# Hybrid sparse-attention layer: modulation rows ahead of the first scaling, second token group scaled by GpSimd, first weight slabs staged in hT, no index scores for 256 tokens, new query-buffer order

## The chip, the cores and the metric

One Trainium2 chip, all 8 NeuronCores. Each core computes one batch element of the layer on its own, with no traffic between the cores. The metric is the device time of the slowest core, in microseconds, as the median of several executions. The engines are TensorE (PE), VectorE (DVE), ScalarE (ACT), GpSimd (POOL) and SyncE (SP), which here only issues DMAs.

## The reference

One layer for 2048 tokens of width 2048 per core:

```python
mod = jax.nn.silu(c) @ w_ada + b_ada
shift, scale, gate = jnp.split(mod, 3, axis=-1)
h = _rms_norm(x, g_norm) * (1.0 + scale[:, None, :]) + shift[:, None, :]
proj = h @ w_in
...
logits = jnp.einsum('bqhd,bsd->bqhs', qic, k_idx).astype(jnp.float32) * IDX_DIM ** -0.5
score = jnp.einsum('bqh,bqhs->bqs', wc.astype(jnp.float32), jax.nn.relu(logits)) * IDX_HEADS ** -0.5
score = jnp.where(causal[None], score, NEG_INF)
_, sel = lax.top_k(score, top_k)          # top_k = 256
...
y = jnp.concatenate([ya, yb], axis=-1) @ w_out
return x + gate[:, None, :] * y
```

`w_in` holds q, k, v and z of 8 heads whose keys are picked by the index scores (top 256 of all earlier tokens), q, k, v and z of 8 heads whose keys are picked by blocks of 256, and 16 small index heads of width 64. A token with fewer than 256 earlier ones takes every earlier key, whatever its index scores.

## The kernel before

Each engine has its own program (`sp`, `pool`, `act`, `dve`, `pe`), and semaphores order them. `Sem.up` counts an event and `Sem.at` gives the count to wait for.

**Prologue.** `xt` is x transposed in four token groups G of 512 tokens, each 16 tiles of 128 x 512 floats (4 MB). Groups 0 and 3 lie in `xlow` (in RI), group 1 in `xhigh` (the upper half of `hT`), group 2 in RP. For G = 0 and 1 ACT squares the tiles, PE sums them with fp32 matmuls, ACT makes the root (`root`, `sds`), and DVE multiplies every tile by it (`normalize`). The modulation vectors come from 32 rows of 1 MB of `w_ada`: `load_ada(n)` brings row n to `adaw[n % 4]` once `column(n - 4)` is done, and `column(n)` on DVE multiplies the row by silu(c), in `scb`, and sums it to one column of `shraw` (n even) or `scraw` (n odd). `columns(dh)` does two of them and the two small operations that make `Shv` and `Avec` of channel tile dh. ACT then writes `hT[:, dh, ...]` for groups 0 and 1 (`modulate`), and PE runs 8 matmuls for each dh, 4 slabs of index-query weights by 2 groups.

Weights come in slabs of 128 columns (1 MB, fp32). `load(n)` on SP brings both halves of slab n to `stg`, and `cast(n)` on POOL writes bf16. `load(n)` waits for the casts of slab n - 1. All DMAs of this part stand in SP's one queue, in program order.

**Main part.** 17 stretches (`NEXT`, one string each) give an order written out in advance: each letter takes the next step of one stream. H is a quarter of a projection, S and P are scores and values of the 128-token attention tiles, N and C the norms, L one index head's logits for one chunk of up to 512 keys, A half of their sum over heads, T the turning of the output, B a thresholding step. PE, ACT, DVE and POOL all walk through the same list. Index scores are made for two query blocks tb of 128 tokens in each of stretches 0 to 7, block p and then block 15 - p. Block tb needs the keys 0 to 128(tb + 1), so its last chunk has 128, 256, 384 or 512 columns. The result of an L goes through one of three PSUM banks (`ring`), and ACT must empty it (ReLU) before the third next step can use the bank. Each half sum A reads eight ReLU results. The query block lies in `qi[slot]` and its head weights in `dgs[slot]`, slot 0 for tb < 8 and 1 for the others. `DG` loads and builds the next. `R`, `RM`, `B`, `K`, `MT` of stretch p + 1 find each row's threshold and write the mask.

Of the kernel before, what the change touches and what calls it, by code (L numbers as in the profile page):

```python
# [7 lines left out]
F32 = mybir.dt.float32  # L8
# [11 lines left out]
TOPK = 256  # L20
# [31 lines left out]
class Dry:  # L52
# [6 lines left out]
    tensor_copy = tensor_tensor = tensor_scalar = scalar_tensor_tensor = tensor_reduce = reciprocal = affine_select = _op  # L59

# [67 lines left out]
def logits():  # L128

    for p in range(8):  # L130
        for tb in (p, 15 - p):
            for ch in range((tb + 4) // 4):
                for n in range(16):
                    yield p, ("L", tb, ch, n)


def head_sums():

    for p in range(8):
        for tb in (p, 15 - p):  # L140
# [3 lines left out]
            if p < 7:  # L144
                yield p, ("DG", p + 1 if tb == p else 14 - p)
# [49 lines left out]
def out_tile(nt):  # L195
# [116 lines left out]
def build_nc():  # L312
# [35 lines left out]
    with es:  # L348
# [1318 lines left out]
```

## Time and profile before

| | us |
|---|---|
| median of 3 runs | 1924.83 |
| lowest and highest | 1922.68, 2031.25 |
| profiled execution | 1923.89 |
| span of its slowest core (3) | 1922.1 |
| spans of the 8 cores | 1912.1 to 1922.1 |

The profile is of one execution. The span runs from the first to the last instruction of a core. The profiled execution is 1.8 us longer than the span of its slowest core and 0.9 us below the median. Of the span PE is busy 95%, DVE 67%, ACT 61%, POOL 14%. In these rows a matmul's duration has its latency in it, so what it costs a busy PE is the distance from its start to the next one's.

### The profile page before, as it was taken

The numbers are of one execution on the slowest core, as the hardware profiler recorded it, in microseconds if no ns is written. First come the engines' busy times: TensorE is split into PE (matmuls) and PEld (weight loads), VectorE is DVE, ScalarE is ACT, GpSimd is POOL, SyncE is SP. The second block draws the span as 40 slices with busy tenths as digits, with TensorE's granted clock in tenths as the row PEclk, the third lists the DMA queues.
The fourth block names the chain that finished last, engine by engine and source line by source line (L and its number), as shares of the span: only waits on it lengthen the run. The fifth ranks groups of instructions, "written<-read, shape, count | busy, mean of one in ns | idle before, by whom it ended". The sixth has DMA issues, their size and how long they took to land.

```text
span 1922.1 us, 53508 instructions; the slowest of 8 cores (1912.1 to 1922.1 us)
## 1 busy us (share of the span) xinstructions
PE 1820.9 (95%) x18408; PEld 1201.3 (63%) x18408; DVE 1282.7 (67%) x2659; ACT 1175.2 (61%) x2267; POOL 277.9 (14%) x298
## 2 busy tenths in 40 slices
PE   7458999999999999999999999999999999999999
PEld 2113455666676757585848586786886878754444
DVE  2696722568778787889788787667675556664333
ACT  3224438788888788889797756557566566630000
POOL 2101510111111111100010351111011002310000
PEclk9667999999999999999999999999999999999999
DMA  9999231313121312212131324334332214786554
GB/s 276 301 340 332 87 116 51 89 51 92 54 87 56 93 51 53 91 41 87 53 92 45 90 84 132 104 100 135 93 95 67 68 46 129 203 226 163 151 156 138
DMA packets 122152, 226.80 MB, mean 118 GB/s; under 512 B 11554, under 2 KB 69154, under 8 KB 116258
## 3 DMA queue, kind: packets, MB, share of 16 engines
q1 hardware_dynamic: 108452, 202.41, 35.5%
q10 hardware_dynamic: 13440, 20.98, 3.1%
q8 instruction: 157, 2.57, 0.6%
q14 instruction: 103, 0.84, 0.2%
HBM read 198.05 MB, written 25.30 MB: 116 GB/s over the span
## 4 chain that ended last, share of the span: by engine, by line
PE 81%; DMA 7%; DVE 6%; issue 3%; ACT 1%; SPq 1%; POOL 0%; DVEq 0%; ACTq 0%; POOLq 0%
PE ps L1478 23%; PE ps L1482 20%; PE ps L1459 12%; PE ps L1522 6%; PE ps L1498 6%; PE ps L1536 6%; DMA RP<-w_ada_t 4%; PE ps L1377 4%; PE ps L1549 2%; DMA stg<-w_in_s 2%; DVE BMX L1075 1%; PE ps L1488 1%; DMA M<-w_ada_g 1%; DVE M L1302 1%; PE ps L1427 1%
## 5 line engine op out<-in xcount | busy, mean ns | idle before, releaser
L1478 PE MATMUL ps<-W,hT 128*128 128x128 bf16 x8192 | 536.0, 219 | 0.7 <-DVE RP L1220 0.7
L1482 PE MATMUL ps<-hT,W 128*128 128x512 bf16 x2048 | 521.9, 380 | 1.7 <-DVE RP L1220 0.7
L959 ACT ACTIVATE P<-ps,small 128x512 bf16<-128x512 f32 (+3 forms) x640 | 388.1, 622 | 179.8 <-PE ps L1498 173.6
L1478 PEld LDWEIGHTS ps<-W,hT 128*128 128x128 bf16 x8192 | 481.1, 98 | 23.2 <-issue 8.4
L1269 DVE TENSOR_TENSOR P<-P,mask 128x512 bf16<-128x512 bf16 (+1 forms) x320 | 207.4, 663 | 169.0 <-ACT P L959 168.0
L734 POOL CAST W<-stg 128x1024 bf16<-128x1024 f32 x136 | 151.4, 1139 | 1055.7 <-PE ps L1482 502.6
L1302 DVE TENSOR_SCALAR_CACHE_REDUCE M<-RI,small 128x384 uint8<-128x384 f32 (+7 forms) x196 | 282.7, 1474 | 1.2 <-DVE small L1312 0.5
L1482 PEld LDWEIGHTS ps<-hT,W 128*128 128x128 bf16 x2048 | 184.3, 98 | 156.4 <-issue 10.9
L1522 PE MATMUL ps<-RP,P 128*128 128x129 bf16 x2176 | 225.5, 220 | 10.3 <-DVE yt L1282 4.2
L1005 ACT ACTIVATE RI<-ps 128x512 bf16<-128x512 f32 (+3 forms) x426 | 211.3, 531 | 37.0 <-PE ps L1536 35.9
L1498 PE MATMUL ps<-RP 128*128 128x128 bf16 x2176 | 221.3, 219 | 2.0 <-ACT RI L1005 0.6
L1536 PE MATMUL ps<-RI 128*128 128x512 bf16 (+3 forms) x640 | 198.8, 348 | 5.1 <-DVE RI L1139 2.0
L1498 PEld LDWEIGHTS ps<-RP 128*128 128x128 bf16 x2176 | 156.4, 97 | 70.8 <-issue 17.9
L1522 PEld LDWEIGHTS ps<-RP,P 128*128 128x128 bf16 x2176 | 156.7, 98 | 60.3 <-issue 22.5
L1261 DVE TENSOR_TENSOR P<-P,BMX 128x256 bf16<-128x256 bf16 (+2 forms) x252 | 79.6, 346 | 82.2 <-ACT P L959 79.1
L1205 DVE SCALAR_TENSOR_TENSOR RP<-ps,small,sd 128x512 bf16<-128x512 f32 x128 | 95.6, 747 | 44.3 <-ACT sd L981 44.1
L1005 ACT ACTIVATE M<-ps 128x512 bf16<-128x512 f32 (+3 forms) x214 | 107.9, 535 | 22.9 <-PE ps L1536 21.8
L1459 PE MATMUL ps<-hT,RI 128*128 128x512 bf16 x512 | 120.9, 379 | 0.3 <-issue 0.3
L1377 PE MATMUL ps<-hT,W 128*128 128x512 bf16 x256 | 75.7, 460 | 45.5 <-ACT hT L847 45.5
L970 ACT ACTIVATE sqt<-ps 128x512 bf16<-128x512 f32 x128 | 76.8, 600 | 54.9 <-PE ps L1482 49.5
L976 ACT ACTIVATE sd<-ps,small 128x512 f32<-128x512 f32 x128 | 88.3, 690 | 19.7 <-PE ps L1488 13.8
L1282 DVE SCALAR_TENSOR_TENSOR yt<-ps,small,RP 128x128 bf16<-128x128 f32 x256 | 78.0, 347 | 17.4 <-PE ps L1559 3.2
(140 smaller groups left out, 1911.8 us busy)
## 6 DMA issues: line engine op xcount, KB each, us to landing
stg<-w_in_s SPq DMA_DIRECT2D x144, 512.0 KB, 5.1
RP<-w_ada_t SPq DMA_DIRECT2D x32, 1024.0 KB, 10.4
M<-w_ada_g SPq DMA_DIRECT2D x64, 256.0 KB, 3.5
BMX<-x SPq DMA_DIRECT2D x42, 256.0 KB, 4.6
out<-sd ACTq DMA_DIRECT2D x42, 256.0 KB, 4.8
RI<-xt SPq DMA_DIRECT2D x8, 1024.0 KB, 13.1
stg<-w_out SPq DMA_DIRECT2D x16, 512.0 KB, 6.1
M<-w_out SPq DMA_DIRECT2D x16, 512.0 KB, 7.0
```

The costliest lines, as they stand in the source:

```text
L734: e.tensor_copy(out=dst[:, 8 * hf:8 * hf + 8, :], in_=stg[hf][:, :, s0:s1]).then_inc(*p_cast.up(n, hf))
L959: e.activation(out=Pt[k % 4][:, 128 * b0:512], in_=PS[n % 3][:, 128 * b0:512], func=AF.Exp, bias=biasc[:, 16 * h + v:16 * h + v + 1], scal ...
L1005: e.activation(out=rts[nl % 9][:, 0:cw], in_=PS[n % 3][:, 0:cw], func=AF.Relu).then_inc(*a_ring.up(n))
L1269: e.tensor_tensor(out=Pt[k % 4][:, 128 * b0:512], in0=Pt[k % 4][:, 128 * b0:512], in1=maskv[:, mo:mo + 128 * (4 - b0)], op=ALU.mult).then_ ...
L1302: e.tensor_scalar(out=junk[:, c0:c0 + 128 * (tb + 1)], in0=sa, scalar1=r["mid"], scalar2=None, op0=ALU.is_ge, op1=ALU.add, accum_out=r["cn ...
L1377: ins = e.matmul(out=PS[QI_BANK[n]], lhsT=slabs[s][:, dh, :], rhs=hT[:, dh, G * 512:(G + 1) * 512], start=(dh == 0), stop=(dh == 15))
L1459: ins = e.matmul(out=PS[3 + nt % 3], lhsT=y, rhs=wob[:, mh, dc * 512:(dc + 1) * 512], start=(mh == 0), stop=(mh == 15))
L1478: ins = e.matmul(out=bank[:, qh * 128:(qh + 1) * 128], lhsT=hT[:, dh, tb * 128:(tb + 1) * 128], rhs=W[r][:, dh, :], start=(dh == 0), stop= ...
L1482: ins = e.matmul(out=bank, lhsT=W[r][:, dh, :], rhs=hT[:, dh, i * 512:(i + 1) * 512], start=(dh == 0), stop=(dh == 15))
L1498: ins = e.matmul(out=bank[:, b * 128:(b + 1) * 128], lhsT=kT[a % 2][:, (tb - v) * 128:(tb - v + 1) * 128], rhs=qT[a % 2][:, tb * 128:(tb + ...
L1522: ins = e.matmul(out=o_half[b // 2][:, b % 2, 0:129], lhsT=Pt[k % 4][:, b * 128:(b + 1) * 128], rhs=Vv[a % 2][:, 4 * j + b - v, 0:129], st ...
L1536: e.matmul(out=bank[:, 0:cw], lhsT=qi[slot][:, col:col + 128], rhs=(kiT, kiT_hi)[hg % 2][:, ch * 512:ch * 512 + cw], start=True, stop=True ...
```

## The change

- **Loads.** The first four rows of `w_ada` are requested ahead of any weight slab. Slabs 0 to 3 no longer pass through `stg`: each goes in one DMA to a part of `hT` (`early`) that holds nothing yet, with a semaphore of its own, so SP waits for no cast there. `cast(0..3)` reads from `early`, and ACT's `modulate(0, dh)` waits for the cast of the slab that lies where it writes.
- **Columns.** DVE makes columns 0 to 3 before it scales group 0, then columns 4 to 31 without anything between them. The two small operations of each channel tile move to ACT (`columns` in `act`).
- **Group 1** is scaled by POOL, 16 operations after `cast(3)`, in place of DVE.
- **Index scores.** Blocks 0 and 1 have none (`ranked`): their 256 tokens have at most 256 keys, POOL clears their scores to 0, and the causal mask does the rest. That is 32 L, 4 A and 2 DG fewer.
- **Order.** In a stretch the block 15 - p now comes first, and then p. The slots of `qi` and `dgs` go by `SLOT_USERS`, so a query block is requested a stretch or more ahead. All strings but three (12, 13 and 16) are new.

```diff
+def ranked(p):
+    return [tb for tb in (15 - p, p) if 128 * tb >= TOPK]
+SLOT_USERS = ((14, 2, 3, 4, 5, 6, 7), (15, 13, 12, 11, 10, 9, 8))
...
 def logits():
     for p in range(8):
-        for tb in (p, 15 - p):
+        for tb in ranked(p):
...
             if p < 7:
-                yield p, ("DG", p + 1 if tb == p else 14 - p)
+                yield p, ("DG", user_behind(tb))
...
+        early = [hT_t[:, 8192 * i:8192 * (i + 1)].rearrange("p (a t) -> p a t", a=4)[:, :, 0:1024].bitcast(F32) for i in range(4)]
...
-                    if n:
+                    if n > 4:
                         e.wait_ge(*p_cast.at(n - 1, hf))
...
+            for n in range(4):
+                load_ada(n)
             for q in range(4):
-                load(q)
+                e.dma_start(out=early[q], in_=wsl_d[q, :, :].rearrange("p (a t) -> p a t", a=4)).then_inc(*d_we[q].up())
                 load_x(1, q)
-                load_ada(q)
-            for n in range(4, 32):
+                load_ada(4 + q)
+            for n in range(8, 32):
                 load_ada(n)
...
             load_qi(15)
+            load_qi(14)
...  (pool)
+                    if n < 4:
+                        e.wait_ge(*d_we[n].at())
+                        e.tensor_copy(out=slabs[n][:, 8 * hf:8 * hf + 8, :], in_=early[n][:, 2 * hf:2 * hf + 2, :].rearrange("p a (b n) -> p a b n", b=4)).then_inc(*p_cast.up(n, hf))
+                        continue
...
-            for n in range(8):
+            for n in range(4):
+                cast(n)
+            e.wait_ge(*a_x.at("r", 1))
+            for dh in range(16):
+                e.tensor_tensor(out=x_tile(1, dh), in0=x_tile(1, dh), in1=sds[1], op=ALU.mult).then_inc(*p_x.up("xn", 1, dh))
+            for n in range(4, 8):
                 cast(n)
...
-                            if tb >= 2:
+                            if 128 * tb >= TOPK:
+                                e.wait_ge(*a_score.at(tb, tb // 4))
                                 e.wait_ge(*v_top.at("range", tb))
+                            else:
+                                e.memset(a, 0.0).then_inc(*p_top.up("all", tb))
+                                e.wait_ge(*p_top.at("all", tb))
...  (act)
+                if G == 0 and dh % 4 == 0:
+                    e.wait_ge(*p_cast.at(dh // 4, 1))
...
+            def columns(dh):
+                e.wait_ge(*v_ada.at(2 * dh + 1))
+                e.activation(out=Shv[:, dh:dh + 1], in_=shraw[:, dh:dh + 1], func=AF.Identity, bias=bsh[:, dh:dh + 1], scale=1.0).then_inc(*a_mod.up("Sh", dh))
+                e.activation(out=Avec[:, dh:dh + 1], in_=scraw[:, dh:dh + 1], func=AF.Identity, bias=bscg[:, dh:dh + 1],
+                             scale=g2[:, dh:dh + 1]).then_inc(*a_mod.up("A", dh))
             for dh in range(16):
+                columns(dh)
                 modulate(0, dh)
                 modulate(1, dh)
...  (dve)
+            e.wait_ge(*a_mod.at("silub"))
+            for n in range(4):
+                column(n)
             for dh in range(16):
                 normalize(0, dh)
...
-            for dh in range(4):
-                columns(dh)
-            for dh in range(4, 16):
-                for xh in ((2 * dh - 8, 2 * dh - 7) if dh < 8 else (dh,)):
-                    normalize(1, xh)
-                columns(dh)
+            for n in range(4, 32):
+                column(n)
...
-            build_dg(0)
             build_dg(15)
+            build_dg(14)
```

**The start of the program, SP and POOL.** SP's requests behind the constants, before (`stg<-w_in_s` is a weight slab in two halves, `hT<-xt` a quarter of group 1, `RP<-w_ada_t` a modulation row):

```order
10 L597 DMA small<-gains 128x5
11 L576 DMA stg<-w_in_s 128x1024 x2
12 L581 DMA hT<-xt 128x4x512
13 L586 DMA RP<-w_ada_t 128x2048
14 L576 DMA stg<-w_in_s 128x1024 x2
15 L581 DMA hT<-xt 128x4x512
16 L586 DMA RP<-w_ada_t 128x2048
```

and now:

```order
10 L625 DMA small<-gains 128x5
11 L614 DMA RP<-w_ada_t 128x2048 x4
12 L629 DMA hT<-w_in_s 128x4x512
13 L609 DMA hT<-xt 128x4x512
14 L614 DMA RP<-w_ada_t 128x2048
15 L629 DMA hT<-w_in_s 128x4x512
16 L609 DMA hT<-xt 128x4x512
```

POOL in the same place, before and now (`hT<-hT,sd` is the scaling of group 1, `BMX` and `mask` are slabs 4 to 7, `sqt` and `yt` the sums of group 3's squares):

```order
9 L734 CAST W<-stg 128x1024 x8
10 L734 CAST BMX<-stg 128x1024 x4
11 L734 CAST mask<-stg 128x1024 x4
12 L747 TENSOR_TENSOR sqt<-sqt,mask 128x512
13 L747 TENSOR_TENSOR yt<-yt,mask 128x512
```

```order
9 L762 CAST W<-hT 128x1024 x8
10 L776 TENSOR_TENSOR hT<-hT,sd 128x512 x16
11 L766 CAST BMX<-stg 128x1024 x4
12 L766 CAST mask<-stg 128x1024 x4
13 L784 TENSOR_TENSOR sqt<-sqt,mask 128x512
14 L784 TENSOR_TENSOR yt<-yt,mask 128x512
```

The modulation rows stand ahead of the slabs, a slab is one request to `hT`, and 16 operations stand between POOL's casts 3 and 4.

**DVE from its first instruction.** A `column` is `BMX,small<-RP,mask`, the scaling of group 0 is `RI<-RI,sd` and that of group 1 `hT<-hT,sd`. Before, and then now:

```order
1 L1094 TENSOR_SCALAR small<-small 128x16
2 L1068 TENSOR_TENSOR RI<-RI,sd 128x512 x16
3 L1075 SCALAR_TENSOR_TENSOR BMX,small<-RP,mask 128x2048 x2
4 L1103 TENSOR_TENSOR small<-small 128x1
5 L1104 TENSOR_SCALAR small<-small 128x1
...
12 L1075 SCALAR_TENSOR_TENSOR BMX,small<-RP,mask 128x2048 x2
13 L1103 TENSOR_TENSOR small<-small 128x1
14 L1104 TENSOR_SCALAR small<-small 128x1
15 L1068 TENSOR_TENSOR hT<-hT,sd 128x512 x2
16 L1075 SCALAR_TENSOR_TENSOR BMX,small<-RP,mask 128x2048 x2
```

```order
1 L1146 TENSOR_SCALAR small<-small 128x16
2 L1148 TENSOR_TENSOR small<-small 128x16
3 L1126 SCALAR_TENSOR_TENSOR BMX,small<-RP,mask 128x2048 x4
4 L1119 TENSOR_TENSOR RI<-RI,sd 128x512 x16
5 L1126 SCALAR_TENSOR_TENSOR BMX,small<-RP,mask 128x2048 x28
```

Nothing but columns is left behind the scaling of group 0.

**PE at the end of stretch 7**, the last one with index scores (`ps<-RI` 128 x 128 or 128 x 512 is an L, 32 x n an A, `ps<-W,hT` an H, `ps<-RP,P` a P, `ps<-RP` an S, `ps<-cbf_s,yt` a T, `ps<-cbf_s,M` the turning of the mask). Before, where block 8 comes last, and now, where block 7 does:

```order
1895 L1478 MATMUL ps<-W,hT 128x128 x16
1896 L1498 MATMUL ps<-RP 128x128 x3
1897 L1549 MATMUL ps<-RI 32x128 x6
1898 L1549 MATMUL ps<-M,RI 32x128 x2
1899 L1536 MATMUL ps<-RI 128x128 x2
1900 L1522 MATMUL ps<-RP,P 128x129 x2
1901 L1536 MATMUL ps<-RI 128x128 x3
1902 L1522 MATMUL ps<-RP,P 128x129
1903 L1536 MATMUL ps<-RI 128x128 x2
1904 L1559 MATMUL ps<-cbf_s,yt 128x128 x4
1905 L1577 MATMUL ps<-cbf_s,M 128x128 x7
```

```order
1893 L1521 MATMUL ps<-W,hT 128x128 x16
1894 L1565 MATMUL ps<-RP,P 128x129 x4
1895 L1521 MATMUL ps<-W,hT 128x128 x16
1896 L1579 MATMUL ps<-RI 128x512 x2
1897 L1541 MATMUL ps<-RP 128x128
1898 L1565 MATMUL ps<-RP,P 128x129 x3
1899 L1521 MATMUL ps<-W,hT 128x128 x16
1900 L1602 MATMUL ps<-cbf_s,yt 128x128 x4
1901 L1565 MATMUL ps<-RP,P 128x129 x2
```

The last chunk of logits is 512 columns wide instead of 128, and fewer of its L stand behind the last H.

## Rows read from the trace of the kernel before

**Rows 1.** The page: busy time, share of the span and instructions of each engine.

```profile
PE 1820.9 (95%) x18408; PEld 1201.3 (63%) x18408; DVE 1282.7 (67%) x2659; ACT 1175.2 (61%) x2267; POOL 277.9 (14%) x298
```

**Rows 2.** The chain that ended last, first 185 us: start, duration, what.

```profile
55.34 15.53 DMA RP<-w_ada_t
...
143.11 12.69 DMA RP<-w_ada_t
...
155.96 2.31 DVE BMX L1075 x2
...
159.82 23.01 PE ps L1377 x88
```

**Rows 3.** Busy time by windows, core 3: last columns PE clock, DMA share, GB/s.

```profile
20.00:50.00 30.00, 21.56 (x43) 8.92 (x41) 15.50 (x20) 12.84 (x13) 10.81 (x6) 0.85 0.98 309
50.00:60.00 10.00, 5.93 (x8) 2.31 (x8) 4.41 (x6) 1.06 (x2) 4.58 (x3) 0.67 0.69 193
60.00:156.00 96.00, 49.56 (x126) 16.42 (x127) 78.82 (x101) 25.77 (x34) 2.25 (x2) 0.64 0.99 338
```

**Rows 4.** SP's requests, core 3: start, duration, line, copy, count.

```profile
36.23 1.77 SPq L576 DMA_DIRECT2D stg<-w_in_s  x2
...
38.77 0.54 SPq L586 DMA_DIRECT2D RP<-w_ada_t  x1
49.15 3.37 SPq L576 DMA_DIRECT2D stg<-w_in_s  x2
```

**Rows 5.** Groups by line, first 160 us: busy, mean ns, idle before, releaser.

```profile
L1075 DVE SCALAR_TENSOR_TENSOR BMX<-RP,mask 128x2048 bf16<-128x2048 f32 x32 | 73.9, 2310 | 21.0 <-DMA RP<-w_ada_t 20.6
```

**Rows 6.** POOL and DVE in order of time, casts and the first columns.

```profile
44.13 7.99 POOL L734 CAST W<-stg 128x1024 bf16<-128x1024 f32 x2 [6.53 <-DMA stg<-w_in_s]
...
45.89 2.28 DVE L1075 SCALAR_TENSOR_TENSOR BMX<-RP,mask 128x2048 bf16<-128x2048 f32 x1
...
48.29 2.93 DVE L1075 SCALAR_TENSOR_TENSOR BMX<-RP,mask 128x2048 bf16<-128x2048 f32 x1
```

**Rows 7.** DVE, then POOL, around 190 us: group 2 scaled, group 3's squares summed.

```profile
191.12 1.30 DVE L1068 TENSOR_TENSOR RP<-RP,sd 128x512 f32<-128x512 f32 x2
...
193.76 3.43 DVE L1068 TENSOR_TENSOR RP<-RP,sd 128x512 f32<-128x512 f32 x2
```

```profile
196.60 1.72 POOL L747 TENSOR_TENSOR yt<-yt,mask 128x512 f32<-128x512 f32 x1
```

**Rows 8.** PE in order of time, stretch 0: narrow logits and their sum.

```profile
285.02 0.24 PE L1549 MATMUL ps<-M,RI 128*32 128x128 bf16 x3
...
285.25 0.34 PE L1536 MATMUL ps<-RI 128*128 128x128 bf16 x3
285.43 1.03 PE L1482 MATMUL ps<-hT,W 128*128 128x512 bf16 x4
```

**Rows 9.** Busy time by windows, core 3: stretches 1 to 7 of the main part.

```profile
360.07:459.21 99.14, 97.58 (x1123) 68.22 (x1120) 75.67 (x153) 84.58 (x171) 13.52 (x16) 1.00 0.23 69
459.21:560.90 101.69, 98.62 (x1126) 68.50 (x1124) 74.80 (x157) 86.15 (x187) 11.19 (x15) 1.00 0.24 70
560.90:664.09 103.19, 100.65 (x1130) 69.13 (x1128) 85.55 (x220) 87.77 (x189) 11.23 (x14) 0.99 0.25 72
664.09:763.94 99.85, 98.24 (x1120) 67.87 (x1119) 83.93 (x215) 85.80 (x183) 11.38 (x14) 0.99 0.21 66
763.94:863.37 99.43, 98.34 (x1126) 68.34 (x1124) 82.47 (x214) 85.83 (x186) 10.65 (x14) 1.00 0.23 73
863.37:964.37 101.00, 98.47 (x1123) 68.60 (x1124) 84.17 (x219) 86.36 (x184) 11.60 (x15) 1.00 0.22 69
964.37:1068.20 103.83, 101.19 (x1129) 69.29 (x1127) 85.92 (x220) 88.28 (x191) 11.23 (x14) 0.99 0.25 71
```

**Rows 10.** PE in order of time, end of stretch 7.

```profile
1062.51 0.22 PE L1536 MATMUL ps<-RI 128*128 128x128 bf16 x1 [0.33 <-ACT P L959]
1063.15 0.28 PE L1522 MATMUL ps<-RP,P 128*128 128x129 bf16 x2 [0.43 <-DVE P L1261]
```

More of the change, by code:

```diff
@@ L59, with slot_of, user_before, user_behind @@
     tensor_copy = tensor_tensor = tensor_scalar = scalar_tensor_tensor = tensor_reduce = reciprocal = affine_select = _op
+def ranked(p):
+    return [tb for tb in (15 - p, p) if 128 * tb >= TOPK]
+SLOT_USERS = ((14, 2, 3, 4, 5, 6, 7), (15, 13, 12, 11, 10, 9, 8))
+def slot_of(tb):
+    return 1 if tb in SLOT_USERS[1] else 0
+def user_before(tb):
+    users = SLOT_USERS[slot_of(tb)]
+    return users[users.index(tb) - 1] if tb < 14 else None
+def user_behind(tb):
+    users = SLOT_USERS[slot_of(tb)]
+    return users[users.index(tb) + 1] if tb not in (7, 8) else None
 def chunks(n, w=512):
@@ L139, in head_sums @@
     for p in range(8):
-        for tb in (p, 15 - p):
+        for tb in ranked(p):
             for ch in range((tb + 4) // 4):
@@ L430, in build_nc @@
         sc, Avec, Shv, bsh, bsc, g2, gq, shraw, scraw, bsc1, c2, tmp16 = (small[:, 16 * i:16 * (i + 1)] for i in range(12))
+        bscg = small[:, 320:336]
         biasc = small[:, 192:320]
@@ L446, in build_nc @@
         d_w = [Sem("d_w%d" % i, 16) for i in range(2)]
+        d_we = [Sem("d_we%d" % i, 16) for i in range(4)]
         d_qs = [[Sem("d_qs%d%d" % (c, G), 16) for G in range(4)] for c in range(2)]
@@ L624, in sp @@
             e.wait_ge(*v_x.at(3, 15))
-            for c in range(2):
-                e.wait_ge(*d_qs[c][0].at())
-            load_qi(0)
             for n in range(10, 13):
@@ L1094, in dve @@
             e.tensor_scalar(out=bsc1, in0=bsc, scalar1=1.0, scalar2=None, op0=ALU.add).then_inc(*v_mod.up("bsc1"))
+            e.wait_ge(*v_mod.at("bsc1"))
+            e.tensor_tensor(out=bscg, in0=bsc1, in1=g2, op=ALU.mult).then_inc(*v_mod.up("bscg"))
+            e.wait_ge(*a_mod.at("silub"))
+            for n in range(4):
+                column(n)
             for dh in range(16):
                 normalize(0, dh)
-            e.wait_ge(*a_mod.at("silub"))
-            e.wait_ge(*v_mod.at("bsc1"))
-            def columns(dh):
-                column(2 * dh)
-                column(2 * dh + 1)
-                e.wait_ge(*v_ada.at(2 * dh + 1))
-                e.tensor_tensor(out=Shv[:, dh:dh + 1], in0=shraw[:, dh:dh + 1], in1=bsh[:, dh:dh + 1], op=ALU.add).then_inc(*v_mod.up("Sh", dh))
-                e.tensor_scalar(out=Avec[:, dh:dh + 1], in0=scraw[:, dh:dh + 1], scalar1=bsc1[:, dh:dh + 1], scalar2=g2[:, dh:dh + 1],
-                                op0=ALU.add, op1=ALU.mult).then_inc(*v_mod.up("A", dh))
-            for dh in range(4):
-                columns(dh)
-            for dh in range(4, 16):
-                for xh in ((2 * dh - 8, 2 * dh - 7) if dh < 8 else (dh,)):
-                    normalize(1, xh)
-                columns(dh)
+            for n in range(4, 32):
+                column(n)
             for n in (1, 3, 5, 7):
@@ L1548, in pe @@
                             for g in range(4):
[L1549 removed]
+                                ins = e.matmul(out=acc[32 * g:32 * g + 32, 0:cw], lhsT=dgs[slot_of(tb)][:, 4 * g + hg, :],
                                                rhs=rts[(nl + 4 * (hg % 2) + g) % 9][:, 0:cw], start=(hg == 0), stop=(hg == 3))
```

95 lines of the change are left out of this document (48 added, 47 removed).

## The prediction

> **What bounds the kernel now.** The page comes first [rows 1]: PE is busy in 95% of the span. But an average over stages hides the first 160 us, so the chain of waits is read next [rows 2]. Up to 156 us it consists mostly of transfers of modulation rows (`RP<-w_ada_t`); the last columns and the last `modulate` follow, and from 159.8 us on PE works without a gap. The prologue therefore ends when the last modulation row has landed and been summed. The windows say why that is at 156 us [rows 3]: from 60 us on the DMA engines are 99% busy and move 338 GB/s; from 20 to 50 us they are as busy at 309 GB/s; from 50 to 60 us they are 69% busy and move 193 GB/s. SP's queue shows the cause of that hole [rows 4]: after the request at 38.8 us nothing is issued for 10.4 us, because slab 3's load waits for the cast of slab 2, and the x tiles and modulation rows stand behind it. Behind the prologue the work is PE's: stretches 1 to 7 take 99.1 to 103.8 us each for nearly the same number of matmuls (1120 to 1130) [rows 9]. That spread is the other thing that a changed order can reach.
>
> **Part 1, the loads.** In the new order SP waits for no cast before slab 4. Some 20 MB is requested in the first 35 us: group 0, four rows, and then by turns a slab, a quarter of group 1 and a row. The hole has no cause left. The bytes are the same, so the gain is the bytes moved earlier, divided by the rate at the end. If only the hole is filled, at the rate of its neighbour, it is 10 us x (309 - 193) GB/s = 1.16 MB, and 1.16 MB / 338 GB/s = 3.4 us. If the whole stretch from 20 to 60 us ran at 338 GB/s, it is 30 x 29 + 10 x 145 = 2.3 MB, or 6.9 us. The second end is possible because slabs no longer go to `stg`, but I don't count on it in full, since the mix of small pieces stays. I take 5.0 us. DVE doesn't stand in the way at first: columns 0 to 3 run while it would otherwise wait for the root of group 0, group 0 is scaled as before, and columns 4 to 7 start at about 46 us as now [rows 6]. ACT's new wait for the casts of slabs 0 to 3 is over before group 1 can be scaled at all, since the last quarter of group 1 stands behind slab 3 in the queue. The two small operations per tile that move to ACT cost nothing: ACT is busy 26 of those 96 us [rows 3]. Behind the last column they stay on the path where DVE's stood. I count that as even.
>
> **Part 2, group 1 scaled by GpSimd.** This takes 16 operations off DVE. DVE's columns already waited 20.6 us in all for rows to land [rows 5], so that gives nothing by itself. What it can cost shows in two places. Two scalings on DVE take 1.30 us alone and 3.43 us once POOL's adds of the same shape run beside them, 1.06 us more each; each POOL add takes 1.72 us [rows 7]. A column takes 2.28 us alone and 2.93 us with POOL's cast beside it [rows 6]. So the two engines take turns, and a column beside POOL's scaling costs up to 1.06 us more. Columns start 2.40 us apart (45.89 to 48.29) [rows 6], so beside POOL they come every 2.40 + 1.06 = 3.46 us, while a row (128 x 2048 x 4 bytes = 1.05 MB) lands every 1.05 / 0.338 = 3.10 us. Over 16 operations DVE falls 16 x 0.36 = 5.8 us behind. There are four row buffers, so the DMA queue runs dry only after DVE has lost most of three landings (9.3 us), less the latency of a request. Afterwards DVE catches up at 0.70 us a column. The cost lies between 0 and 5.8 us. I take 1.0, near the low end, because the buffers are as many as the lag needs.
>
> A rule of the Trainium skill speaks against this part. The row shows turns taken at a cost of 1.06 us each [rows 7]; the page "SBUF — State Buffer" (section "SBUF: two separate sides") says that the SBUF port pair of VectorE and GpSimd is an exclusive lock held for a whole instruction, also against a VectorE operation with two SBUF inputs, which a column is. By that rule all 16 holds fall on columns; without it POOL's work would cost the columns nothing, and the time would be 1.0 us lower.
>
> **Part 3, no index scores for blocks 0 and 1.** Removed from PE are 16 L of 128 columns, 16 of 256, and two A of each width. Three narrow L start 0.18 us before the next step (285.25 to 285.43), 0.06 us each, and eight matmuls of an A take 0.23 us (285.02 to 285.25) [rows 8]. With the double for 256 columns this is 16 x 0.06 + 16 x 0.12 = 2.9 us and 2 x 0.23 + 2 x 0.3 (the wider ones, not quite double, because part of it is fixed) = 1.1 us, together 4.0 us. PE is the bound there, so all of it counts. ACT loses 32 ReLUs and DVE two small builds, which were hidden. POOL's two clears stand where it is 11 to 14% busy [rows 9]. The wait of the first L for the index keys stays as it is.
>
> **Part 4, the new order.** Stretches 3 and 7 are the long ones (103.2 and 103.8 us), 2 and 6 are between (101.7, 101.0), and 1, 4 and 5 are short (99.1 to 99.9) [rows 9]. This follows the width of the last chunk of the block that comes last. With block 15 - p last, it is 128 columns wide in stretches 3 and 7, 256 in 2 and 6, 384 or 512 in 1, 4 and 5. The order of the program shows the mechanism at the end of stretch 7: the L of a narrow chunk stand among short steps with no H between them. PE then runs at the pace of ACT's ReLUs and the next exponentials, and its waits appear [rows 10]. In the new order block p comes last, and its last chunk is 384 (p = 2), 512 (3), 128 (4), 256 (5), 384 (6) and 512 (7). Only one stretch ends narrow instead of two, and one in between instead of two. The other narrow chunks are now in mid-stretch between H steps, as block 4's was in stretch 4, which took 99.9 us. With 99.5 us for four stretches, 103.5 and 101.0 for the others, stretches 2 to 7 take 602.5 us instead of 609.0. Stretches 0 and 1 lose their narrow openings, for another 1 to 2 us. The whole term is at most -8; on the other side the strings differ in many more places, and one stretch like 3 in place of one like 5 costs 4 us. Bounds are -9 and +3, and I take -6. Requesting query blocks earlier hides nothing that PE waited for. In the prologue, SP's second query block delays the next slab by one short request.
>
> **The sum**, against the profiled execution of 1923.9 us (0.9 below the median): -5.0 + 1.0 - 4.0 - 6.0 = -14.0, so 1909.9 us. This is 0.7%, and what a measurement of this kernel can tell from no change is taken as 2%.
>
> **Rivals.**
> - The order gives nothing, its stalls only move: 1923.9 - 5.0 + 1.0 - 4.0 = 1915.9. For it speaks that the stalls are many small ones and ACT is busy 84 to 88 us of each stretch [rows 9]. Against it is the regularity by width.
> - The turns with GpSimd set the pace in full, so that the hole's gain is lost: -5.0 + 5.8 - 4.0 - 6.0 gives 1914.7. This needs the row buffers to absorb nothing.
> - The loads bring nothing, since the queue is full anyway and the hole only moves behind the larger first batch: 1923.9 + 1.0 - 4.0 - 6.0 = 1914.9. Against it is the 69% share in the hole.
> - Slower than before: ACT becomes the bound at the openings of stretches 2 to 7, where the wide block now starts. Its ReLUs of 512 columns come together with the stretch's first exponentials, and PE waits for the ring. If every one of the six then takes the 103.8 us of the worst now, they take 622.8 instead of 609.0, +13.8, and the sum is -5.0 + 1.0 - 4.0 + 13.8 = +5.8: 1929.7. It decides from 8 us on in these six. Against it: stretch 5 opens with a wide chunk already and takes 99.4 us.
> - More than forecast: all of 20 to 60 us at full rate (-6.9), no lag (0), the order -9: 1904.0.
>
> **How the numbers follow.** The forecast has 0.50 (about 1905 to 1914), the order without gain 0.15, GpSimd's turns 0.10, loads without gain 0.08, slower by the openings 0.07, more than forecast 0.10. The predicted time is 1910. The range of 1901 to 1921 leaves out the slower case and what lies beyond the largest gain. Less than 1886 us would need 38 us, which no bound comes near (0.01), and over 1963 needs a harm nearly seven times that of the worst case above (0.02); 0.97 is left for within 2%.
>
> **What would show it.** In the profile of the changed kernel the window from 50 to 60 us should have a DMA share above 0.95, and core 3's last column should end near 154 us instead of 158.3. The second half of columns while POOL scales should take about 3.3 us each, and wait little for rows. Stretches 2, 3, 6 and 7 should be near 99.5 us, 4 near 103.5 and 5 near 101. Stretch 1 should be near 96. The forecast is wrong if the last column comes no earlier, if DVE's columns never wait for a row behind group 1's root, or if the wide openings show PE waiting for ACT.

## The result and the profile after

| | before | after |
|---|---|---|
| median, us (17 runs each) | 1924.83 | 1921.67 |
| lowest, us | 1921.50 | 1918.33 |
| ratio, 95% interval | | 0.9984 [0.9976, 0.9991] |
| slowest core of the profiled execution, us | 1922.1 (core 3) | 1919.8 (core 4) |
| mean of its eight cores, us | 1917.1 | 1914.8 |

The change is real and small: 3 us, where 14 were forecast, and 0.7 us above the upper end of the range. Three of the 17 executions before (2031 to 2135 us) and two of those after (2037 and 2074) ran slow, with some cores at a lower granted clock, and the ratio and all times of the experiments leave such executions out.

The page of the changed kernel, busy time of each engine [rows 1]. PE has 64 instructions and 14 us fewer, POOL 50 us more:

```profile
PE 1806.6 (94%) x18344; PEld 1197.0 (62%) x18344; DVE 1277.6 (67%) x2610; ACT 1176.8 (61%) x2265; POOL 327.5 (17%) x316
```

**The loading part**, changed kernel, core 3, same windows as [rows 3]: the hole at 50 to 60 us is closed (share 1.00, 312 GB/s), 20 to 50 us moves 339 GB/s, and the rest 327 in place of 338:

```profile
20.00:50.00 30.00, 16.93 (x35) 6.90 (x33) 22.64 (x27) 9.89 (x10) 5.86 (x3) 0.83 1.01 339
50.00:60.00 10.00, 5.37 (x8) 2.02 (x8) 2.74 (x4) 2.00 (x2) 4.34 (x4) 0.83 1.00 312
60.00:154.00 94.00, 53.39 (x136) 17.11 (x136) 72.69 (x52) 36.92 (x68) 55.03 (x20) 0.76 0.99 327
```

Its columns, first as a group of the first 160 us [rows 5], then two beside POOL's scaling and the last ones in order of time [rows 6]. Beside POOL a column takes 3.12 to 3.16 us, alone 2.29. By 136 us DVE has caught up with the rows, and waits for each one again, 3.87 us for the one that stands behind slab 4:

```profile
L1126 DVE SCALAR_TENSOR_TENSOR BMX<-RP,mask 128x2048 bf16<-128x2048 f32 x32 | 86.2, 2694 | 34.2 <-DMA RP<-w_ada_t 32.4
```

```profile
88.41 3.12 DVE L1126 SCALAR_TENSOR_TENSOR BMX<-RP,mask 128x2048 bf16<-128x2048 f32 x1
...
91.64 3.16 DVE L1126 SCALAR_TENSOR_TENSOR BMX<-RP,mask 128x2048 bf16<-128x2048 f32 x1
...
135.69 2.29 DVE L1126 SCALAR_TENSOR_TENSOR BMX<-RP,mask 128x2048 bf16<-128x2048 f32 x1
...
141.85 2.29 DVE L1126 SCALAR_TENSOR_TENSOR BMX<-RP,mask 128x2048 bf16<-128x2048 f32 x1 [3.87 <-DMA RP<-w_ada_t]
...
151.36 2.29 DVE L1126 SCALAR_TENSOR_TENSOR BMX<-RP,mask 128x2048 bf16<-128x2048 f32 x1 [0.81 <-DMA RP<-w_ada_t]
```

The last column ends at 153.7 us on core 3 (before: 158.3). On all cores it ends at 153.0 to 155.4, before at 151.5 to 158.3: the mean moved only from 155.3 to 153.9.

**Stretches 1 to 7**, changed kernel, core 3, against [rows 9]. Stretches 1, 2, 4 and 5 are as forecast (96.4, 99.7, 103.1, 100.9); 3, 6 and 7 are 101.2, 100.9 and 101.6, not 99.5. Stretches 2 to 7 sum to 607.3 us, where they took 609.0 before and 602.5 were forecast:

```profile
351.58:447.93 96.35, 94.72 (x1090) 66.59 (x1087) 75.55 (x157) 79.99 (x156) 13.96 (x17) 1.00 0.21 67
447.93:547.60 99.67, 98.64 (x1125) 68.51 (x1123) 74.80 (x151) 85.85 (x184) 11.43 (x15) 1.00 0.24 71
547.60:648.81 101.21, 98.68 (x1125) 67.99 (x1123) 84.52 (x220) 86.92 (x188) 11.36 (x15) 1.00 0.23 71
648.81:751.87 103.06, 99.97 (x1130) 68.63 (x1127) 84.62 (x218) 87.38 (x187) 11.16 (x14) 1.00 0.24 75
751.87:852.76 100.89, 98.41 (x1121) 68.39 (x1119) 81.61 (x215) 85.78 (x184) 11.16 (x14) 1.00 0.22 64
852.76:953.64 100.88, 98.48 (x1125) 68.50 (x1123) 83.74 (x216) 86.55 (x187) 11.17 (x14) 1.00 0.22 67
953.64:1055.21 101.57, 98.51 (x1123) 68.04 (x1123) 85.13 (x217) 86.26 (x185) 11.17 (x14) 1.00 0.22 68
```

**Stretches 8 to 10**, on which the prediction is silent, changed kernel, its slowest core 4. Stretches 9 and 10 take 83.0 and 79.8 us; before they took 76.1 and 75.4 on most cores and 79.6 on the worst. PE is busy for 78.0 and 76.8 us of them, at a mean granted clock of 0.98 (third number from the end; 1.00 is the upper of its two levels throughout):

```profile
1056.55:1134.95 78.40, 77.06 (x954) 59.29 (x954) 71.63 (x166) 49.67 (x99) 38.35 (x50) 1.00 0.28 83
1134.95:1217.92 82.97, 77.97 (x938) 60.22 (x939) 51.66 (x97) 48.98 (x95) 8.94 (x8) 0.98 0.45 113
1217.92:1297.76 79.84, 76.81 (x939) 59.90 (x938) 54.22 (x98) 47.77 (x82) 9.02 (x9) 0.98 0.42 107
```

Who waits in these two stretches on core 4 (engine, line, releaser: us in total, times, longest), and one such place in order of time. DVE waits 4.24 us for a gate row (`w_ada_g`, 256 KB, two buffers). The small outputs (L1325) and mask products (L1312) of the attention stand behind it on DVE; PE stands idle for 2.98 us before its next values (L1565), and the profile names DVE's `yt` as the releaser:

```profile
DVE M L1373 <- DMA M<-w_ada_g: 16.0, 11, 4.2
...
PE ps L1565 <- DVE yt L1325: 7.9, 3, 3.0
...
DVE M L1383 <- DMA M<-w_ada_g: 2.3, 1, 2.3
```

```profile
1185.83 0.75 DVE L1373 SCALAR_TENSOR_TENSOR M<-M,small 128x512 f32<-128x512 f32 x1 [4.24 <-DMA M<-w_ada_g]
...
1189.09 0.75 DVE L1373 SCALAR_TENSOR_TENSOR M<-M,small 128x512 f32<-128x512 f32 x1
...
1190.02 0.61 DVE L1325 SCALAR_TENSOR_TENSOR yt<-ps,small,RP 128x128 bf16<-128x128 f32 x2
...
1190.77 0.28 PE L1565 MATMUL ps<-RP,P 128*128 128x129 bf16 x2 [2.98 <-DVE yt L1325]
```

The transfers of the changed kernel in these stretches, cores 4 and 3: KB, median us from issue to landing. The core with the long stretches is the one on which a row takes 4.3 us:

```profile
M<-w_ada_g SPq DMA_DIRECT2D x34, 256.0 KB, 4.3
```

```profile
M<-w_ada_g SPq DMA_DIRECT2D x37, 256.0 KB, 3.4
```

### The profile page after: what moved, and what is told of

It reads as the page before. It is cut to its first block, busy times and chain, and to the rows that moved or that the text cites. A ratio compares the mean times of both kernels' runs of the same rounds, so it can differ in the third digit from the quotient of the medians.

```text
span 1919.8 us, 53232 instructions; the slowest of 8 cores (1908.3 to 1919.8 us)
## 1 busy us (share of the span) xinstructions
PE 1806.6 (94%) x18344; PEld 1197.0 (62%) x18344; DVE 1277.6 (67%) x2610; ACT 1176.8 (61%) x2265; POOL 327.5 (17%) x316
## 4 chain that ended last, share of the span: by engine, by line
PE 78%; DVE 7%; DMA 6%; issue 5%; SPq 2%; ACT 1%; DVEq 0%; POOL 0%; ACTq 0%; POOLq 0%
PE ps L1521 23%; PE ps L1525 19%; PE ps L1502 12%; PE ps L1565 6%; PE ps L1541 6%; PE ps L1579 5%; PE ps L1420 2%; DMA RP<-w_ada_t 2%; DMA M<-w_ada_g 2%; DVE BMX L1126 2%; PE ps L1592 2%; DMA stg<-w_in_s 1%; PE ps L1531 1%; DVE M L1345 1%; SPq L614 1%
## 5 line engine op out<-in xcount | busy, mean ns | idle before, releaser
L1312 DVE TENSOR_TENSOR P<-P,mask 128x512 bf16<-128x512 bf16 (+1 forms) x320 | 208.5, 667 | 164.6 <-ACT P L1010 163.7
L766 POOL CAST W<-stg 128x1024 bf16<-128x1024 f32 x128 | 135.9, 1088 | 1030.9 <-PE ps L1525 515.9
L1565 PE MATMUL ps<-RP,P 128*128 128x129 bf16 x2176 | 227.1, 220 | 15.1 <-DVE yt L1325 9.7
L1056 ACT ACTIVATE RI<-ps 128x512 bf16<-128x512 f32 (+3 forms) x404 | 205.5, 539 | 43.0 <-PE ps L1579 38.5
L1565 PEld LDWEIGHTS ps<-RP,P 128*128 128x128 bf16 x2176 | 157.5, 98 | 67.9 <-issue 27.8
L1579 PE MATMUL ps<-RI 128*128 128x512 bf16 (+3 forms) x608 | 194.9, 353 | 4.1 <-DVE RI L1182 2.0
L1126 DVE SCALAR_TENSOR_TENSOR BMX<-RP,mask 128x2048 bf16<-128x2048 f32 x32 | 84.7, 2647 | 35.7 <-DMA RP<-w_ada_t 34.1
```

The costliest lines, as they stand in the source:

```text
L766: e.tensor_copy(out=dst[:, 8 * hf:8 * hf + 8, :], in_=stg[hf][:, :, s0:s1]).then_inc(*p_cast.up(n, hf))
L1056: e.activation(out=rts[nl % 9][:, 0:cw], in_=PS[n % 3][:, 0:cw], func=AF.Relu).then_inc(*a_ring.up(n))
L1126: e.scalar_tensor_tensor(out=adaj, in0=adaw[n % 4], scalar=1.0, in1=scb, op0=ALU.mult, op1=ALU.mult, accum_out=(shraw, scraw)[w][:, dh:dh ...
L1312: e.tensor_tensor(out=Pt[k % 4][:, 128 * b0:512], in0=Pt[k % 4][:, 128 * b0:512], in1=maskv[:, mo:mo + 128 * (4 - b0)], op=ALU.mult).then_ ...
L1565: ins = e.matmul(out=o_half[b // 2][:, b % 2, 0:129], lhsT=Pt[k % 4][:, b * 128:(b + 1) * 128], rhs=Vv[a % 2][:, 4 * j + b - v, 0:129], st ...
L1579: e.matmul(out=bank[:, 0:cw], lhsT=qi[slot][:, col:col + 128], rhs=(kiT, kiT_hi)[hg % 2][:, ch * 512:ch * 512 + cw], start=True, stop=True ...
```

## The experiments

Time is the mean over the runs that the ratio compares. The stretches are means over the eight cores of the profiled execution, worked out from the first matmul of each stretch on each core. "Last" is the worst of the eight for stretches 9 + 10.

| kernel | time | ratio to before | main part opens | 0 to 8 | 9 + 10 (last) |
|---|---|---|---|---|---|
| before | 1924.9 | | 274.3 | 867.7 | 152.3 (154.9) |
| after | 1921.3 | 0.9984 | 272.1 | 863.1 | 157.3 (162.8) |
| e1 loading part alone | 1924.2 | 1.0000 [.9988, 1.0013] | 271.5 | 867.2 | 155.1 (160.3) |
| e2 order part alone | 1921.8 | 0.9990 [.9981, .9999] | 274.5 | 863.1 | 156.8 (163.4) |
| e3 after, strings 9 to 16 of before | 1919.0 | 0.9971 [.9959, .9983] | 272.7 | 863.0 | 154.8 (158.2) |
| e4 after, four gate buffers | 1915.7 | 0.9961 [.9947, .9975] | 271.8 | 863.0 | 152.2 (154.8) |
| e5 before, four gate buffers | 1922.8 | 0.9988 [.9979, .9998] | 274.5 | 868.0 | 151.6 (152.2) |
| e6 e5 + loading part | 1919.7 | 0.9972 [.9961, .9983] | 271.6 | 867.5 | 152.0 (152.9) |
| e7 e5 + no scores, nothing moved | 1917.7 | 0.9964 [.9951, .9977] | 274.6 | 863.0 | 152.2 (153.2) |
| e9 e5 + order part | 1916.2 | 0.9942 [.9919, .9965] | 273.4 | 863.4 | 151.5 (153.0) |
| e8 e4, group 1 on VectorE | 1916.6 | 0.9959 [.9944, .9973] | 272.5 | 863.4 | 152.5 (155.6) |
| e11 e4 without the staging | 1917.7 | 0.9949 [.9926, .9972] | 276.2 | 862.4 | 151.5 (151.9) |
| e10 e4, stretches 0, 3, 4, 5 of before | 1926.7 | 0.9996 [.9972, 1.0020] | 272.6 | 875.3 | 152.7 (156.3) |
| e12 e4, string 0 of before | 1913.7 | 0.9946 [.9931, .9961] | 270.2 | 861.0 | 151.1 (151.5) |

The kernel before stood at 1927.5 beside e9, e10 and e11 and at 1924.8 to 1925.3 beside the others. The mean of its cores moved far less, 1918.9 against 1917.6 to 1918.5, so these three are read by their times, and not by their ratios. With four to six runs of a kernel, a difference in time of some 2 us between two of them is not clear of the noise: e4's four runs lie between 1913.3 and 1919.1. The stretches tell more.

**e1 and e2, the two halves.** e1 has these parts of the diff and not the rest; e2 the rest and not these:

```diff
+            for n in range(4):
+                load_ada(n)
...
+                e.dma_start(out=early[q], ...).then_inc(*d_we[q].up())
...
+                e.tensor_tensor(out=x_tile(1, dh), in0=x_tile(1, dh), in1=sds[1], op=ALU.mult)...   # on pool
```

> The kernel before with the loading part of the change alone (modulation rows summed first, group 1 scaled on GpSimd, four slabs staged in hT); the order of the steps, the blocks 0 and 1 and the query buffers stay. Theory A (the two halves add up, and the order's half is where the gain was lost): the main part opens at 272 to 273 us on every core, where cores 0, 3, 5 and 7 opened at 276.5; stretches 0 to 16 are as before, and the time falls by 3 to 4 us, to about 1921. Theory B (the earlier opening is given back behind it, since cores 1 and 6 open later than before by 1 to 2 us and the slowest core is set elsewhere): 1924 to 1925, no change.

> The kernel before with the other half alone: the strings, no index scores for blocks 0 and 1, the new order of blocks and query buffers; the loading part stays. Theory A: stretches 0 to 7 together 7 us shorter (96.4, 99.7, 101.3, 103.3, 101.0, 100.9, 101.6 for 1 to 7), stretches 8 to 10 together 3 us longer on the best core and up to 8 more on the worst; the time falls by 0 to 3 us, to 1922 to 1925. Theory B (this half brings the 10 us that were forecast for it, and the loading part nothing): about 1915.

e1 opens the main part 2.8 us earlier in the mean, and its time doesn't move: 2.8 us are given back in stretches 9 and 10 (160.3 us on the worst core), theory B in its result, though at a place it did not name. e2 brings 3 us, with stretches 0 to 8 4.6 us shorter and 9 + 10 4.5 longer; its time is 0.2 below theory A's range. Forecast for this half were 10.

**e3, whose fault is stretch 9?** `NEXT[9:]` of the kernel before in the changed kernel; the letters used up by the end of stretch 8 are the same.

> The changed kernel with the strings 9 to 16 of the kernel before; all other parts are those of the changed kernel. Theory A1 (the new order of letters in stretches 9 and 10 made them longer): stretches 9 and 10 are 76.1 and 75.4 us again on most cores, the time falls by 2 to 5 us, to 1917 to 1919. Theory A2 (what made them longer is when the gate rows land, behind slab loads in SyncE's queue, whatever the letters): VectorE still waits for gate rows in stretch 9 on the slow cores, stretch 9 lies between 77 and 83 us, the time is 1920 to 1923.

Between the theories: 2.3 us faster than the changed kernel, so part lies in the letters, but 9 + 10 still takes 154.8, not 151.5. DVE's waits for gate rows between 1080 and 1340 us are 9.7 us on the mean core, against 11.8 in the changed kernel and 5.1 before.

**e4, earlier requests for the gate rows.**

```diff
-        gadaw = [M[:, 1024 * i:1024 * (i + 1)].bitcast(F32) for i in range(2)]
+        gadaw = [t[:, 1024 * i:1024 * (i + 1)].bitcast(F32) for t in (M, BMX) for i in range(2)]
...
                     load_gate(1)
+                    e.wait_ge(*p_gate.at(7, 39))
+                    load_gate(2)
+                    load_gate(3)
...
-                        n = 16 * s[1] + s[2] + 2
+                        n = 16 * s[1] + s[2] + 4
```

> The changed kernel with four buffers for the gate rows in place of two (the new two lie where the mask products' tables were, free once stretch 8's last product is made), so that each row's transfer is issued two GA steps earlier. Theory A2 (gate rows set the ends of stretches 9 and 10 on the slow cores): VectorE's waits for gate rows in stretches 9 and 10 are gone, stretch 9 is 76 to 77 us and stretch 10 75.3 us on all cores, and the time falls by 3 to 6 us, to 1916 to 1919. Theory A1 (the letters did it): the waits go, the stretches stay within 1 us of 78.5 and 75.5, and the time is 1920 to 1922.

Theory A2: 5.5 us off the changed kernel, as a mean of runs. Here are e4's core 4, the same waits and the same two stretches as above. The 16.0 and 2.3 us are 0.5 and 1.2 now, and stretch 10 takes what PE's work takes. Stretch 9 is 5.2 us shorter, 3.0 of it idle time of PE; the other 2.2 are PE's busy time, with the granted clock at 1.00 instead of 0.98. So a wait can cost more than it lasts. Not every core came to A2's 76 to 77 us in stretch 9: this one took 77.8 and core 0 79.5 (last section).

```profile
DVE M L1386 <- DMA M<-w_ada_g: 1.2, 1, 1.2
...
DVE M L1376 <- DMA M<-w_ada_g: 0.5, 1, 0.5
```

```profile
1134.43:1212.25 77.82, 75.80 (x939) 58.52 (x939) 51.96 (x97) 48.80 (x95) 8.12 (x8) 1.00 0.51 127
1212.25:1287.57 75.32, 75.32 (x940) 58.47 (x939) 53.94 (x98) 47.80 (x82) 9.03 (x9) 1.00 0.37 114
```

**e5 and e6, the same edit in the kernel before and in e1.**

> The kernel before with four buffers for the gate rows in place of two and nothing else. Theory A2 (late gate rows are a cost of 0 to 3.5 us a core that the kernel before has as well, 76.0 to 79.6 us in its stretch 9): the waits for gate rows go, stretch 9 is 75.7 to 76.3 us on all cores, and the slowest core gains 2 to 4 us: 1921 to 1923. Rival: the kernel before lost next to nothing there, and the changed kernel alone has the trouble: 1924 to 1925.

> The kernel before with the loading part of the change and four gate row buffers. Theory C (the loading part's earlier opening is real, and is hidden by later gate rows: VectorE waited 8.9 us for them on the mean core in stretches 9 to 11, against 5.8 before): 3 to 4 us faster than the kernel before with four buffers alone, so 1917.5 to 1919. Rival B (the earlier opening is given back elsewhere): the same as that kernel within 1 us, 1921 to 1923.

Four buffers gain 2.5 us in the kernel before, which stood at 1925.3 beside e5 (its stretch 9 is 76.0 to 76.8 us now, 79.6 at worst without), and 5.5 in the changed one. With the waits for gate rows out of the way the loading part is worth 3.1 us (e5 to e6), the difference that theory C gives, though the time, 1919.7, is 0.7 us above its range. On top of the order part it is worth less, 0.5 us between e9 and e4 by time, 1.2 by the mean of their cores (1911.1 and 1909.9), though the main part opens 1.7 us earlier; that difference stays open.

**e7 and e9, the scores without the order, and with it.** In e7 the order of before stays (block 2's query block is requested at the start, since block 0 needs none):

```diff
+DROPPED = tuple([(k, tb) for k in "LA" for tb in (0, 1)] + [("DG", 1), ("DG", 2)])
...
-            steps.append((p, step))
+            if step[:2] not in DROPPED:
+                steps.append((p, step))
```

> The kernel before with four gate row buffers, in which the L and A steps of blocks 0 and 1 are taken out of the strings and nothing is moved: order of blocks, of letters and the loading part stay. Theory D (the removed streaming is worth its 4.0 us, and it comes out of stretches 0 and 1 alone): stretch 0 is 2.5 and stretch 1 1.5 us shorter, 2 to 7 as before, and the time is 4 us under that of the kernel before with four buffers, 1917 to 1919. Rival: where the steps stood TensorE waits now for norms or the exponential, and half of it is lost: 1919 to 1921.

> The kernel before with the order half of the change (strings, no scores for blocks 0 and 1, order of blocks and query buffers) and four gate row buffers; the loading part is that of before. It stands against the kernel that only drops the scores (1917.7 us in the mean), so the difference is the new order alone. Theory G (the new order is worth nothing: what it gains in stretches 1, 2, 3 and 7, 8.6 us, it gives back in 0, 4, 5 and 8, 8.4 us): 1917 to 1918.5. Rival H (the order brings the 6 us forecast, or at least 3): 1912 to 1915.

The removed scores are worth 5.0 us in stretches 0 to 8 and 5.1 in the time, which is D and somewhat more. But 4.0 of it comes out of stretch 0 (78.8 us) and only 0.6 out of stretch 1, not 2.5 and 1.5. On core 1, from e5 to e7, PE's busy time in stretch 0 falls from 80.6 to 77.8 us, its idle time from 2.0 to 0.9, and the mean granted clock is 1.00 instead of 0.98. In stretch 1 its busy time falls from 97.6 to 95.0 us, and its idle time grows from 1.5 to 3.0.

The new order is worth nothing in stretches 0 to 8, 863.4 against 863.0 us in the mean: it gains 9.2 us in 1, 2, 3 and 7 and loses 9.6 in 0, 4, 5 and 8. In stretch 0 a part of the loss is clock: e7 has 1.00 there on all cores, e9 0.96 to 1.00, and the stretch takes 79.5 to 79.7 us on the three cores at 1.00, 80.9 on two at 0.98 and 82.3 to 82.6 on three at 0.96. In the time the order is worth 1.5 us, between theories G and H and nearer to G, and 1.2 us by the mean of their cores (1912.3 and 1911.1). The ratios would make it 4.2 us, inside H, by the slower kernel before beside e9. Here are the sums of stretches 0 to 8 on core 3, first e7, then e9, each with its stretches 0, 2 and 4. On this core the order gains 3.0 in stretch 2 (the last chunk there is 384 wide now instead of 256) and loses 3.7 in 4 (128 instead of 512). That the width is the reason is argued from this pattern and was not tried by itself:

```profile
274.66:353.43 78.77, 77.84 (x786) 48.84 (x786) 20.11 (x47) 56.35 (x104) 6.43 (x7) 1.00 0.13 42
...
452.89:555.15 102.26, 99.00 (x1126) 68.38 (x1124) 75.28 (x157) 86.20 (x187) 11.49 (x16) 1.00 0.26 70
...
657.41:757.14 99.73, 97.88 (x1121) 67.53 (x1119) 84.78 (x216) 85.90 (x186) 11.36 (x14) 1.00 0.25 67
...
sum 863.59, PE 843.96 PEld 584.78 DVE 662.78 ACT 704.65 POOL 125.97; mean PE 93.77 PEld 64.98 DVE 73.64 ACT 78.29 POOL 14.00
```

```profile
275.12:354.62 79.50, 77.47 (x786) 48.94 (x786) 20.21 (x47) 57.40 (x104) 6.36 (x7) 1.00 0.16 42
...
450.54:549.84 99.30, 98.44 (x1126) 68.37 (x1123) 74.69 (x151) 85.86 (x183) 11.71 (x15) 1.00 0.27 72
...
650.84:754.25 103.41, 100.11 (x1129) 68.74 (x1127) 85.04 (x218) 87.36 (x187) 11.16 (x14) 1.00 0.27 73
...
sum 861.59, PE 841.79 PEld 585.08 DVE 662.72 ACT 706.77 POOL 126.29; mean PE 93.53 PEld 65.01 DVE 73.64 ACT 78.53 POOL 14.03
```

**e8, group 1 scaled on VectorE again**, two normalizes ahead of each channel tile's columns at first, then one, as before.

> The changed kernel with four gate row buffers and group 1 scaled on VectorE again, interleaved with the columns as in the kernel before. Theory E (the columns that take 3.16 us beside GpSimd in place of 2.29 hold the loading part back): the last column ends 1 to 3 us earlier, at 151 to 153, the main part opens at 269 to 271 on most cores, and the time is 1913.5 to 1915. Rival F (the rows' transfers set the last column, since VectorE catches up with them by 136 us): the last column stays at 153 to 155 and the time at 1915.5 to 1916.5.

Rival F by the last column (150.8 to 156.4 us, mean 154.2; e4: 153.6), and nearly by the time, 0.9 us above e4 with four runs of each, which is within the noise. GpSimd's turns cost nothing that shows.

**e11, slabs 0 to 3 through `stg` again**, with rows first and group 1 on GpSimd kept.

```diff
-                e.dma_start(out=early[q], in_=...).then_inc(*d_we[q].up())
+                load(q)
```

> The changed kernel with four gate row buffers and the first four slabs loaded through stg again, each behind the cast of the one ahead of it; rows first and group 1 on GpSimd stay. Theory J (the 50:60 hole that the staging closes is what opened the main part earlier): the last column ends at 156 to 158 and the main part opens 2 to 4 us later, 1918 to 1920. Rival K (all 16 DMA engines are busy either way, so that the staging only changes which bytes come first, and the rows that are asked for first do it): the last column stays at 153 to 155, the time at 1915 to 1917.

Theory J: the last column ends at 155.6 to 158.6, 4.1 us later in the mean, and the main part opens 4.5 us later. The time is 2.0 us longer, 1917.7, between the ranges of J and K. So the staging is worth 4 us of the opening. In the kernel before the last column ended at 155.3 without it; rows first and GpSimd's scaling without the staging end it later by 2.4 us, and which of the two does it wasn't tried.

**e10, better stretches put together.** e4 with string 0 and the strings and block order of stretches 3 to 5 from e7.

```diff
-    return [tb for tb in (15 - p, p) if 128 * tb >= TOPK]
+    pair = (p, 15 - p) if p in (3, 4, 5) else (15 - p, p)
+    return [tb for tb in pair if 128 * tb >= TOPK]
```

> The changed kernel with four gate row buffers, in which string 0 and strings 3, 4 and 5 (with their order of blocks, the narrow block first) are those of the kernel before without the steps of blocks 0 and 1; all others are the changed kernel's. Theory G (each stretch carries its own length, whatever stands ahead of it): stretch 0 is 78.8, 3 and 4 together 202.2, 5 is 99.1 us, which makes 5 to 6 us together, and the time is 1910 to 1911.5. Rival I (what a stretch leaves over, its next one pays): the stretches behind the exchanged ones grow by half of that, and the time is 1913 to 1915.

Both fell. Stretches 0, 4 and 5 came out at 78.8, 99.9 and 99.3 us, but 3 and 6 at 111.1 and 110.1. Where the order of blocks flips (13, 2 then 3, 12; and 5, 10 then 9, 6), two users of one query buffer follow each other directly. e10, core 3, PE's wait at the opening of stretch 3, on the transfer of the query block:

```profile
PE ps L1583 <- DMA RI<-qi_s: 7.2, 1, 7.2
```

This stretch takes 110.4 us, 9.1 more than in the changed kernel: beside the wait, PE's busy time is 100.9 instead of 98.7 us at a mean granted clock of 0.97 instead of 1.00.

**e12, string 0 alone.**

> The changed kernel with four gate row buffers, in which string 0 alone is that of the kernel before without the steps of blocks 0 and 1; no query buffer's turn changes by it. Theory G' (a string can be exchanged by itself where the order of the blocks stays, and stretch 0 of the kernel that only drops the scores is 1.9 us shorter): stretch 0 is 78.8 us on every core, all others stay, and the time falls from 1915.7 to about 1914. Rival: the shorter stretch 0 only catches up with something late in stretch 1: 1915.5 to 1916.

Stretch 0 is 78.8 to 79.0 us on every core at a granted clock of 1.00 (e4: 79.3 to 82.6 us at 0.96 to 1.00), stretches 1 to 8 stay within 0.3 us in the mean, and the time falls by 2.0, as theory G' has it. By time alone the rival's 1915.5 is not excluded, but stretch 1 is no longer than before. This kernel is 11 us faster than the one before (1924.8 beside it) and 7.6 faster than the changed one.

## Why the prediction missed

The forecast was -5.0 (loads) + 1.0 (turns) - 4.0 (scores) - 6.0 (order) = -14.0. In the two profiled executions the mean core moved by -2.3: the opening -2.2, stretches 0 to 8 -4.6, stretches 9 and 10 +5.0, the rest -0.5.

- **Order, -6.0: this step failed.** e7 and e9 give nothing in stretches 0 to 8 (863.0 and 863.4 us) and 1.5 us in the time. "The width of the last chunk" was a true regularity for the stretches that get longer (4 forecast at 103.5, 103.1 found; 5 at 101, 100.9 found), and it put stretches 3, 6 and 7 too low by 1.4 to 2.1 us each: with the narrow end gone they still take more than stretches 4 and 5 took, and why is not shown. Nor did the sum hold stretches 0 (80.6, where e7 has 78.8) and 8 (+1.1). The rival "the order gives nothing" had the mechanism, with 1915.9; together with what follows it is what happened.
- **Stretches 9 and 10: missing from the sum**, 5.0 us in the mean core and more in the slowest. The prediction went up to stretch 7, though strings behind it change too. DVE's waits for gate rows are in the trace of before as well, here its core 3 in stretches 9 and 10:

```profile
DVE M L1330 <- DMA M<-w_ada_g: 8.7, 7, 2.3
```

  With two buffers a row's request waits until DVE has used the row two before it, and the row then takes 3.2 to 4.3 us to land (medians of the cores). Whatever shifts the letters or the transfers changes whether DVE has other work for so long. e4 shows the cause, e3 that a part hangs on the letters.
- **Loads, -5.0: too large for the metric.** Window, share and core 3's last column came as said. But the term was sized on core 3, the latest core of one execution. Its hole at 50 to 60 us had a DMA share of 0.69; cores 5 and 7 had 0.65, core 0 0.82, and the other four 0.88 to 0.92, so half of the cores had little to fill. The mean last column moved by 1.4 us and the mean opening by 2.2 (2.9 between e5 and e6). On core 3 the hole was filled at 312 GB/s, and the stretch behind it ran at 327 in place of 338. e1 shows that by itself this part brings no time at all, because the gate rows take it back.
- **GpSimd's turns, +1.0.** Columns beside POOL took 3.16 us and mostly started 3.27 us apart, against 3.46 forecast as the upper end; the lag was caught up before the last row. The lock of the port pair that the Trainium skill describes ("SBUF — State Buffer", section "SBUF: two separate sides") agrees with the 2.29 and 3.16 us, but e8 shows that it costs no time here, since transfers set the last column.
- **Scores, -4.0.** 5.0 us between e5 and e7, more than the steps' own time by the idle time and the granted clock of stretch 0, and less by the idle time that stretch 1 gained.
- **The slowest of eight.** Within one execution the cores differ by 8.1 to 14.5 us in the changed kernel and by 5.3 to 10.8 in e4. A wait that strikes one core or another enters the metric at its worst, so e4 gains more in the time (5.5) than in the mean of its cores over all runs (1914.2 to 1909.9, 4.3).

## What to carry to other kernels

Cost an edit to a written-out order in all stretches whose strings change, and take the term as a range about zero unless the counter-stretches are summed too: here 9.2 us of gain stood beside 9.6 us of loss. Before a gain upstream is booked, look for waits on short transfers with two buffers further down on an engine that is not the bound: here they swallowed a whole opening gain, and two more buffers gave it back. Where the metric is the slowest core, size a term on the mean core and judge it by the spread. When a stretch grows by more than its waits, look at its granted clock: here a wait of 7.2 us cost 9.1.

## What was not expected of the hardware

With the gate rows covered, a small loss stays in stretch 9 at one fixed place: PE stops in the middle of a projection step and the profile finds nothing that it waits for ("issue"). e8, core 1:

```profile
1190.50 0.62 PE L1526 MATMUL ps<-W,hT 128*128 128x128 bf16 x8 [2.75 <-issue]
```

The profile's transfer view lists instruction queues. From 1173 to 1188 us core 1 has packets on q14 alone and none on q8; it resumes 1.5 us after the next one on q8 has landed. In the same time core 3, which doesn't stop, has two. The packet that core 1 lacks starts 16.3 us after the one before it on q8, core 3's 11.8 us after. First core 1, then core 3 (packets, MB, share):

```profile
q14 instruction: 2, 0.02, 0.3%
```

```profile
q8 instruction: 2, 0.03, 0.8%
```

The Trainium skill says ("Runtime: NRT & Kernel Launch", section "Instruction fetch mechanics") that an engine's instructions are refilled in 16 KB blocks by a DMA queue of its sequencer, and that this is mostly hidden. The packets on q8 are 16 KB each, which agrees; here one was late while gate rows and slabs filled the queue, and PE stopped for 0.8 to 2.8 us on 8 of the 16 cores of e4 and e8. On three of the eight (e4's core 0, e8's cores 1 and 7) stretch 9 also had a mean granted clock of 0.98, with PE busy for 77.1 to 77.4 us instead of 75.6, and took 79.5 to 80.3 us; without a stop and at 1.00 it takes 75.7 to 76.0. No run changed this queue, so that the traffic delays it is only argued.

The gate rows of the changed kernel landed after 3.2 to 3.6 us (median) on four cores and 4.0 to 4.3 on the other four of the same execution. Why a core is slow in one execution and not in the next stays open.
